# Hybrid encoder trunk on one core: unit 0's opening reordered, three pieces of VectorE work moved to GpSimd, the score mask to TensorE

**Profile.** The page is one execution under the profiler, slowest core; times in us unless marked ns, Lnnn a source line. Parts: engine busy times, 40 slices in busy tenths (PEclk is TensorE's granted clock), DMA queues, the critical chain, the costliest instruction groups (busy, mean ns, idle before and its releaser), DMA issues. The chain is left out here.

```text
span 1685.0 us, 18075 instructions
## 1 busy us (share of the span) xinstructions
PE 1334.8 (79%) x5530; PEld 768.2 (46%) x5530; DVE 1342.9 (80%) x3353; ACT 406.1 (24%) x984; POOL 1131.6 (67%) x1043
## 2 busy tenths in 40 slices
PE   7987989789897399887987788987978937756657
PEld 6667644346474174454474363444545412222222
DVE  8948999985778898996768899996668888687663
ACT  5422223233111212324120321322221122001010
POOL 1005776787765876777667676777777777777773
PEclk9989899898899699988999989999999969989899
DMA  9369999999999999999999999999999999999997
GB/s 288 123 209 365 409 406 404 388 351 377 406 406 400 366 385 405 407 363 356 397 404 410 403 405 406 407 367 375 392 405 409 409 410 409 409 410 409 409 410 312
DMA packets 202148, 639.62 MB, mean 380 GB/s; under 512 B 22667, under 2 KB 39941, under 8 KB 202053
## 3 DMA queue, kind: packets, MB, share of 16 engines
q0 software_dynamic: 147728, 537.72, 81.7%
q1 hardware_dynamic: 49628, 99.92, 16.2%
q10 hardware_dynamic: 4696, 0.83, 0.2%
HBM read 637.35 MB, written 1.05 MB: 379 GB/s over the span
## 5 line engine op out<-in xcount | busy, mean ns | idle before, releaser
L669 POOL DMA_INDIRECT arena<-in_peer_u_dram,expert x512 | 561.4, 1097 | 316.3 <-issue 133.0
L669 POOL DMA_INDIRECT arena<-in_peer_v_dram,expert x512 | 562.4, 1098 | 197.7 <-issue 137.2
L2726 PE MATMUL bank<-arena,diag 128*128 128x512 f32 x768 | 441.3, 658 | 220.6 <-DMA arena<-in_peer_v_dram,expert 154.0
L2011 DVE SCALAR_TENSOR_TENSOR arena<-arena,normed 128x1024 f32<-128x1024 f32 x364 | 435.1, 1225 | 60.6 <-DMA arena<-in_peer_u_dram,expert 55.6
L2729 PE MATMUL bank<-arena,diag 128*128 128x512 f32 x768 | 419.8, 630 | 0.0
L2726 PEld LDWEIGHTS bank<-arena,diag 128*128 128x128 f32 x768 | 137.8, 204 | 418.8 <-issue 363.9
L2729 PEld LDWEIGHTS bank<-arena,diag 128*128 128x128 f32 x768 | 156.7, 204 | 205.5 <-issue 205.5
L2009 DVE SCALAR_TENSOR_TENSOR arena<-arena,bank 128x1024 f32<-128x1024 f32 x148 | 177.0, 1219 | 80.7 <-DMA arena<-in_peer_u_dram,expert 80.1
L1158 ACT ACTIVATE diag<-ident,weight 128x128 f32<-128x128 f32 x384 | 130.8, 392 | 237.9 <-DVE weight L2028 138.3
L2022 DVE SCALAR_TENSOR_TENSOR x<-arena,weight,x 128x1024 f32<-128x1024 f32 x96 | 123.4, 1285 | 19.7 <-DMA arena<-in_peer_v_dram,expert 18.1
L2102 PEld LDWEIGHTS bank<-h_cm,wring 128*128 128x128 f32 x768 | 92.9, 199 | 11.5 <-issue 6.2
(11 more groups left out here) (494 smaller groups left out, 1523.9 us busy)
## 6 DMA issues: line engine op xcount, KB each, us to landing
wring<-in_w_in_dram SPq DMA_DIRECT2D x40, 1024.0 KB, 11.6
wring<-in_peer_w_q_dram SPq DMA_DIRECT2D x25, 1024.0 KB, 12.5
wring<-in_w_out_dram SPq DMA_DIRECT2D x16, 1024.0 KB, 10.8
arena<-in_peer_u_dram,expert POOLq DMA_INDIRECT x512, 12.4
arena<-in_peer_v_dram,expert POOLq DMA_INDIRECT x512, 14.0
arena<-in_peer_w_q_dram SPq DMA_DIRECT2D x7, 1024.0 KB, 10.4
wring<-in_w_in_dram SPq DMA_DIRECT2D x4, 512.0 KB, 14.5
x<-in_x_dram SPq DMA_DIRECT2D x2, 512.0 KB, 6.6
```

Source lines behind the costliest of these rows:

```text
L669: nc.gpsimd.indirect_dma_start(out=rows[g % RING], out_offset=None, in_=tables[kind], in_offset=bass.IndirectOffsetOnAxis(ap=expert[:, n % ...
L2011: ins = stt(row, row, 1.0, hb, ALU.mult, ALU.mult, accum_out=dots[:, slot:slot + 1])
L2726: half = mm(bank[6][:, :], d, row[:, 0:512], start=first, stop=end)
```

**Starting point.**

| what | value |
|---|---|
| median of 3 runs | 1686.82 us (1686.65 to 1690.89) |
| the profiled execution: time, span | 1686.79 us, 1685.0 us |
| busy share: TensorE, VectorE, ScalarE, GpSimd | 79%, 80%, 24%, 67% |
| chain of waits that ended last | DMA 7%, of it the two expert tables 4% and 4% |
| GpSimd in 0 to 130 us | memset 128x1024 0.95 to 0.98 us; memset 128x128 0.28 us; idle from 30 us on |
| granted TensorE clock, 90 to 100 us; 100 to 110 us; the other 10 us stretches to 130 us | 0.63; 0.85; 1.00 |

**Task.**

```python
h = rms_norm(x, norm_mix[l]); cols = h @ w_in[l]
# differential attention, per block of 128 queries
s = jnp.einsum('bqhmd,bkhmd->bhmqk', q, k) * scale
s = jnp.where(k_chunk[None, :] <= q_chunk[:, None], s, -jnp.inf)     # chunks of 64
p = softmax(s); a = p[:, :, 0] - lam_full * p[:, :, 1]; o = rms_norm(a @ v, subln) * (1 - lam_init)
# S5: complex diagonal scan; input map scaled by coef
bbar_re = coef_re[..., None] * br - coef_im[..., None] * bi
bbar_im = coef_re[..., None] * bi + coef_im[..., None] * br
xr, xi = associative_scan(abar, bbar @ u); y = xr @ c_re - xi @ c_im + d_skip * u; GLU; rms_norm
# RWKV-7: delta rule over tokens, per head; bonus = sum(r * k * r_k) * v
S = S * w_t + sa * b_t + v_t * k_t
x = x + concat(y_A, y_B, y_C) @ w_out[l]
# PEER: top 16 of 128*128 experts in each of 8 heads
x = x + sum(gate * gelu(u_tab[expert] . h) * v_tab[expert])
```

**Patch.** The level masks are computed on GpSimd by compares (`is_lt`) instead of shifts, the S5 input map is made there too, and so are the masked levels 2 to 5 of unit 0. For every unit the score mask becomes a product of a row of ones with a row of -1e30, added by TensorE into the score bank, and VectorE's memset goes. In unit 0 alone, `right_side` goes before `level_product(5)` on TensorE and `o_length` before `s5_output`; on VectorE `s5_scan(1)` goes before `right_side`, `inverted("o")` before `s5_skip`, and the bonus products from `products()` to behind `attended()`.

```diff
 # GpSimd
+            def level_masks():
+                pool.wait_ge(st_pos, 1)
+                for k in range(LEVELS):
+                    own.add(PS(level[:, k, :], xi[:], float(1 << k), -2.0, ALU.is_lt, ALU.mult))
+                    own.add(PS(below[:, k, :], xi[:], float(2 << k), None, ALU.is_lt))
+                pool.wait_ge(s_pool, own.count)
+                own.add(PT(level[:, :, :], level[:, :, :], below[:, :, :], ALU.add))
+                pool.wait_ge(s_pool, own.count)
+                PT(lower0[:], lower0[:], level[:, 0, :], ALU.mult).then_inc(st_fill, 1)
+                pool.wait_ge(st_fill, 2)
 ...
+            def input_map():
+                pool.wait_ge(st_pos, 2)
+                pool.wait_ge(s_b, 16 * B_LOADS)
+                crb, cib = (s5p[:, i, :].unsqueeze(2).broadcast_to([P, 16, GCH]) for i in (3, 4))
+                own.add(PT(b_t[:, 0], crb, b_raw[:, 0], ALU.mult))
 ...
+                        ins = PT(dst, b_t[ps_, 2 * ri].rearrange("p (a b) c -> p a b c", b=4),
+                                 b_t[ps_, 2 * ri + 1].rearrange("p (a b) c -> p a b c", b=4), op)
 ...
+                ins.then_inc(st_bd, 1)
+            def masked_levels():
+                pool.wait_ge(masked, 1)
+                pool.wait_ge(ms_ok, 1)
+                for k in range(2, LEVELS):
+                    if k > 2:
+                        pool.wait_ge(pr_ps, k - 2)
+                    PT(ms[k % 2][:, :, :], mT[:, :, :], level[:, k:k + 1, :].broadcast_to([P, HEADS, P]), ALU.mult).then_inc(ms_ok, 1)
+                    pool.wait_ge(ms_ok, k)
+            level_masks()
+            input_map()
+            masked_levels()
 # ScalarE: o_scaled() split off from o_roots(), called just before it
 # VectorE
 ...
                 def score_max(pairs):
-                    for m in range(2):
-                        ins = V.memset(banks[m][0:CHUNK, :, kv - CHUNK:kv], -1e30)
-                    own.add(ins)
-                    dve.wait_ge(s_dve, own.count)
 ...
                 def products():
-                    tt(rw["rp"][:, :, :], rr, rw["ep"][:, :, :], ALU.mult)
-                    own(tt(rw["k2"][:, :, :], rw["k2"][:, :, :], rr, ALU.mult))
-                    for b in range(2):
-                        ins = ts(rw["rk"][:, b, :], rw["k2"][:, b, :], col("rw_r_k", layer, b), None, ALU.mult)
-                    own.add(ins)
+                    own.add(tt(rw["rp"][:, :, :], rr, rw["ep"][:, :, :], ALU.mult))
+                    if n:
+                        bonus_products()
 ...
                     decay()
-                    setup_input()
-                    level_masks()
+                    dve.wait_ge(st_fill, 2)
                     products()
                     inverse_begun()
                     rest_masked()
                     qk_sums()
-                    next_level(2)
                     qk_normed()
-                    next_level(3)
                     s5_turn(0)
-                    next_level(4)
                     s5_scan(0)
                     lambdas()
                     score_max((0, 1))
-                    next_level(5)
                     s5_turn(1)
                     combined(0)
                     combined(1)
+                    s5_scan(1)
                     right_side()
-                    s5_scan(1)
                     s5_back_re()
                     carried()
                     s5_back_im()
                     outputs_begun()
+                    inverted("o")
                     s5_skip()
-                    inverted("o")
                     attended()
+                    bonus_products()
                     outputs()
 # TensorE
 ...
-                            last = mm(score_banks(n, (hp,), m)[:, j, :], qT[ms_, 2 * hp + j, :], kT[ms_, 2 * hp + j, 0:kv], start=True, stop=True)
+                            dst = score_banks(n, (hp,), m)[:, j, :]
+                            mm(dst, qT[ms_, 2 * hp + j, :], kT[ms_, 2 * hp + j, 0:kv], start=True, stop=False)
+                            last = mm(dst[:, kv - CHUNK:kv], head_ones[0:1, :], eps[0:1, 2:3].broadcast_to([1, CHUNK]), start=False, stop=True)
 ...
                     level_update(4)
+                    right_side()
                     level_product(5)
-                    right_side()
                     level_update(5)
 ...
                     solve_lower()
-                    pe.wait_ge(z_ok, 2)
+                    o_length()
                     s5_output()
-                    o_length()
                     spread("o")
                     outputs()
```

More of the change, by code:

```diff
@@ L267, in build_program @@
         small = sb("small", [P, 64])
-        eps = sb("eps", [P, 2])
+        eps = sb("eps", [P, 3])
         cum = sb("cum", [P, 2, P + 1])
@@ L307, in build_program @@
         ti, pi, xi = (work[:, P * i:P * i + P].bitcast(I32) for i in range(3))
-        shift = work[:, 3 * P:3 * P + LEVELS].bitcast(I32)
         above = rows[8][:, LEVELS * P:LEVELS * P + P].bitcast(I32)
-        mask_i = rows[8][:, 0:LEVELS * P].bitcast(I32).rearrange("p (a b) -> p a b", b=P)
+        below = rows[8][:, 0:LEVELS * P].rearrange("p (a b) -> p a b", b=P)
         def scratch(at, shape):
@@ L633, in _ @@
             own.add(nc.gpsimd.memset(eps[:, 1:2], RW_EPS))
+            own.add(nc.gpsimd.memset(eps[:, 2:3], -1e30))
             own.add(nc.gpsimd.iota(ti[:], pattern=[[1, P]], base=0, channel_multiplier=0))
@@ L637, in _ @@
             pool.wait_ge(st_iota, 1)
-            own.add(nc.gpsimd.iota(shift[:], pattern=[[1, LEVELS]], base=0, channel_multiplier=0))
             own.add(nc.gpsimd.memset(u4[:], 0.0))
@@ L645, in _ @@
             pool.wait_ge(st_fill, 1)
+            PT, PS = nc.gpsimd.tensor_tensor, nc.gpsimd.tensor_scalar
+            def level_masks():
[8 more added lines that the diff above has]
+                pool.wait_ge(st_fill, 2)
             chunk_used(pool, 0, "bc1")
@@ L651, in _ @@
             pool.dma_start(lam_raw[:, :], A["da_lambda"].rearrange("l a b -> (l a b)").unsqueeze(0).broadcast_to([P, 512])).then_inc(s_lam, 16)
+            def input_map():
[3 more added lines that the diff above has]
+                own.add(PT(b_t[:, 0], crb, b_raw[:, 0], ALU.mult))
+                own.add(PT(b_t[:, 1], cib, b_raw[:, 1], ALU.mult))
+                own.add(PT(b_t[:, 2], crb, b_raw[:, 1], ALU.mult))
+                own.add(PT(b_t[:, 3], cib, b_raw[:, 0], ALU.mult))
+                pool.wait_ge(s_pool, own.count)
+                for ri, op in ((0, ALU.subtract), (1, ALU.add)):
+                    for q in range(2):
+                        ps_ = slice(64 * q, 64 * q + 64)
+                        dst = bd[ps_, :, ri, :].rearrange("p a (b c) -> p a b c", c=32)[:, :, :, 16 * q:16 * q + 16]
+                        ins = PT(dst, b_t[ps_, 2 * ri].rearrange("p (a b) c -> p a b c", b=4),
+                                 b_t[ps_, 2 * ri + 1].rearrange("p (a b) c -> p a b c", b=4), op)
+                        if ri + q < 2:
+                            own.add(ins)
+                pool.wait_ge(s_pool, own.count)
+                ins.then_inc(st_bd, 1)
[10 more added lines that the diff above has]
+            masked_levels()
             tables = [A[name].rearrange("l e d -> (l e) d") for name in ("peer_u", "peer_v")]
@@ L862, in o_squares, with o_scaled, o_roots @@
                     act.wait_ge(o_sq_ok, n + 1)
-                def o_roots():
+                def o_scaled():
                     own.add(A_(normed[:, n % 2, 512:1024], bank[3][:, :], ACT.Copy, scale=subln[:, layer:layer + 1]))
                     act.wait_ge(s_act, own.count)
+                def o_roots():
                     act.wait_ge(oss_ps, n + 1)
@@ L1005, in first @@
                     solved(1)
+                    o_scaled()
                     o_roots()
@@ L1205, in masks @@
                 own.add(ts(head_ones[:], above[:, :], 0.0, None, ALU.is_equal))
[L1207 to L1214, removed]
             def vectors():
@@ L1265, in setup_factors @@
                 own(tt(ci, ci, tmp, ALU.subtract))
[L1266 to L1276, removed]
-                dve.wait_ge(s_dve, own.count)
[L1278 to L1286, removed]
+                tt(ci, ci, den, ALU.mult).then_inc(st_pos, 1)
+                dve.wait_ge(st_pos, 2)
             def lambda_sums():
@@ L1445, in decay, with bonus_products @@
                     dve.wait_ge(cum_ok, n + 1)
+                def bonus_products():
+                    own(tt(rw["k2"][:, :, :], rw["k2"][:, :, :], rr, ALU.mult))
+                    for b in range(2):
+                        ins = ts(rw["rk"][:, b, :], rw["k2"][:, b, :], col("rw_r_k", layer, b), None, ALU.mult)
+                    own.add(ins)
                 def products():
```

**Estimate beforehand.** From about 130 us the DMA engines were taken as the bound, so an earlier end of unit 0 moves the kernel's end equally. Gains of 1 + 3.4 + 1 = 5.4 us gave 1681.5 us, range 1677 to 1686.

**Outcome.** New time over old: 1.009, so slower.

The changed kernel takes 1704.71 us (1698.45 to 1709.0, 8 runs), the kernel before 1688.97 us (1686.65 to 1691.84, 10 runs): a ratio of 1.009, 95% interval 1.0075 to 1.0105. It is slower by about 15.7 us. The profiled execution of the changed kernel took 1703.14 us, its span is 1701.3 us.

What follows compares the result with a forecast made beforehand.

Steps and rivals of the forecast that it cites:

- the score mask gives back an estimated 0.6 us in 8 small products: Unit 0 on TensorE before 80 us: the added mask products cost 0.6 us of the waits saved there.
- the change acts before the first gather: Whole kernel: only unit 0's opening changes, and its earlier end moves the kernel's end by the same amount.
- 1 us by 80 us: Unit 0 on TensorE: waits for VectorE before token turns and Q/K turns shrink, less the mask's cost; about 1 us gained.
- The strongest rival: Unit 0: GpSimd needs four times its fill time, TensorE waits about 8 us, end near 1690 us; chance of slower 0.07.
- the 36 us predicted: GpSimd in unit 0: the S5 input map ends near 36 us, ahead of the turns at 41.5 us.
- The order: Unit 0 behind 80 us: head lengths fill TensorE's idle time and VectorE ends the S5 scan 2 us earlier; 3.4 us.
- 1 us for the clock behind it: Unit 0 around the spread, granted clock 0.63 in 90 to 100 us: less idle before it gives back an estimated 1 us.
- twice the fill time per element: GpSimd in unit 0: its work was priced at twice per element of a 128x1024 fill, which took 0.95 us.

**Why the prediction was wrong.**

**The main cause.** The score mask as 1-row products on TensorE costs the whole of the loss. Put alone into the kernel before, it gave 1705.02 us (ratio 1.0088); with it taken out of the changed kernel and all else kept, 1686.19 us (ratio 0.9993). The changed kernel took 1704.71 us, the kernel before 1688.97 us. Within the change the mask products cost 1704.71 - 1686.19 = 18.5 us.

**The step that failed** is the term "the score mask gives back an estimated 0.6 us in 8 small products". The prediction names no row for it; 0.6 us is half of what the eight score products took before (16 records in 1.19 us, 0.074 us apart), as if 1-row products of half as many columns followed their neighbours in the same way. They do not: the eight score and eight mask products took 7.20 us. With mask products of 64 rows in the same rows of the array, as many and as wide, they took 2.54 us, and the kernel 1687.65 us. At full clock a score product, a mask product and the two changes took 0.42 + 0.36 = 0.78 us; without changes the four records took 4 x 0.079 = 0.32 us. That leaves (0.78 - 0.32) / 2 = 0.23 us for a change. The Trainium skill, "TensorEngine Tiling (Array Packing)", Tiling Modes, says that changing the tiling mode drains TensorE. The traces agree as far as a pause stands at every change; that these 0.23 us are such a drain is not shown by a run.

The kernel before had a place with such a change, a 64-row product ahead of products of 32 rows. Its two records took 32.72 - 32.31 = 0.41 us, as long as a score product ahead of a mask product:

```profile
32.31 0.48 PE L2227 MATMUL bank<-rw_lora,lora_w 64*128 64x128 f32 x2
32.72 0.37 PE L2225 MATMUL bank<-rw_lora,lora_w 32*128 32x128 f32 x1
```

**What the stretch did behind itself.** In the three traces with alternating 1-row products in unit 0 the granted clock fell to 0.50 by the end of the stretch; in the traces of the kernel before, with the memset put back, with the 64-row products and with the new order alone it was 1.00 from 70 to 80 us. The three groups behind the stretch took 86.40 - 80.62 = 5.78 us, against 3.68 us with the memset put back. With the stretch's own 6.0 us that is 8.1 us by then. Not all of it lasts: from the first score to the first gather were 68.5 us in the trace of the changed kernel (141.89 - 73.42) and 62.0 us with the memset put back (133.31 - 71.31), where the granted clock was 0.83 from 90 to 100 us. In the time the kernel with the mask products in unit 0 alone took 1694.86 us, 8.7 us more than with none.

**The later units.** The prediction priced the mask in unit 0 only ("the change acts before the first gather"), though the change puts the products into every unit: for the others the term stood at nothing, without a reason. Taking them out of units 1 to 3 gave back 9.9 us. In unit 2 four score and four mask products took 759.61 - 756.51 = 3.10 us, and four score products alone 0.65 us. How these become 9.9 us is read from waits and not shown by a run of its own: VectorE, whose program is in order, waits longer for the scores and the probabilities of unit 2, so it frees its gathered rows later, and GpSimd, which needs their buffers, waited 4.48 us in unit 2 and 4.48 us in unit 3. VectorE's waits from 730 to 830 us, changed kernel first (line waited for: us, times, longest):

```profile
DVE small_a L1441 <- ACT wring L884: 11.8, 2, 7.9
DVE small_a L1432 <- PE bank L2226: 6.6, 2, 4.6
```

and the kernel before:

```profile
DVE small_a L1420 <- ACT wring L836: 9.5, 2, 6.3
DVE bank L1406 <- PE bank L2202: 2.8, 1, 2.8
```

That is 18.4 us of waiting instead of 12.3 us.

**GpSimd's part.** The prediction expected 1 us by 80 us from TensorE's two waits for VectorE, 1.1 us before the token turns and 0.9 us before the Q/K turns. They did not shrink; they read 1.34 and 1.61 us. From the spread to the first score are 28.40 us in the changed kernel (73.42 - 45.02) and 28.43 us before (69.05 - 40.62), where the spread came 4.4 us earlier and VectorE was late for it. So the moves to GpSimd gained nothing on TensorE's path, and beside the other traces in which the spread came later they cost something there: all four traces with them have 28.40 us and the wait of 1.61 us, while the order alone has 27.58 us and 0.79 us, and the mask products alone 27.68 us and 0.89 us. Ahead of the Q/K turns VectorE's last product ran beside a masked level of GpSimd and took 1.37 us instead of 0.29 us. VectorE did start its products as soon as the spread was there, but it then stood waiting for TensorE (2.02 us before the first masking), so most of what was taken from it was not the limit. The strongest rival, GpSimd at four times its fill time, so slow that TensorE waits for the input map, came half true. GpSimd's 128x256 products took 0.61 to 1.06 us, 2.6 to 4.5 times the 0.24 us of a fill of that size, and the map ended at 43.7 us, later than the 36 us predicted. But TensorE came to it only at 45.6 us, in a trace in which two projections ahead had run at the lower clock (see what stays open); in the kernel before it came to these turns at 41.55 us, where a map at 43.7 us would have been late by an estimated 2 us. With the order alone the kernel took 1683.13 us, with order and GpSimd 1686.19 us; the intervals of the two ratios, 0.9952 to 0.999 and 0.9977 to 1.0009, overlap, so whether the moves cost something in the whole time is not settled.

**The order.** This step was right. With the order alone the wait before the S5 output went from 2.06 to 0.38 us, and the head lengths fill the rest. The prediction gave 3.4 us for it and 1 us for the clock behind it, 4.4 us together; in the time the order alone is worth 0.29% (0.10 to 0.48%), about 4.9 us. Between the traces of the kernel before and of the order alone, the stretch from the scores to the first gather became 7.5 us shorter. About 3.2 us of that are waits (2.06, 0.72 and 0.82 us against 0.38 us). The S5 output, the lengths and the spread took 2.99, 1.87 and 2.08 us before, when the granted clock was 0.63 from 90 to 100 us, and 1.95, 1.05 and 1.16 us then, at 1.00: another 2.8 us.

**What stays open.** Two projections early in unit 0 took 7.13 us in the trace of before and 9.80 us in that of the changed kernel, at a granted clock of 0.50 from 34 to 40 us. They took 8.83 us with the mask products alone, which change nothing on TensorE ahead of them, and 10.07 us with the order alone, so neither GpSimd's work nor the mask is needed for it. Why the clock fell there in some traces was not tried. How much of the later units' 9.9 us goes through the two waits of GpSimd is open as well: with the 64-row mask products, where the kernel took 1687.65 us, one wait of 4.30 us stood in unit 2 of the profiled run, 1692.7 us.

**What to carry to other kernels.**

A matmul's price is not set by its columns alone. Here a 1-row product between products of 64 rows delayed both sides, by 0.23 us at each change. Not every change of the row count costs as much: in the kernel before, going from 128 rows to the 64 of the score products and back took about 0.1 us each time (the group ahead took 0.99 us up to the next start and the one behind 0.99 us, where the same groups elsewhere took 0.90 and 0.89 us). Look for a place in the trace where such products already alternate, and take the price from there; or keep the row count of neighbouring products the same (putting the odd ones together may also help, but no run here tried it). What was saved here was small, two memsets of VectorE of 0.27 us each in unit 0:

```profile
70.83 0.55 DVE L1406 MEMSET bank<- 64x256 f32 x2
```

And work moved onto an engine that the other units share is paid in each of them, so a change in every unit has to be priced in every unit.

**What the runs showed of the hardware.**

VectorE slows beside GpSimd. In the changed kernel a 128x128 product of VectorE began 0.04 us after a masked level of GpSimd and ended only when that was over, on the way to the Q/K turns; one of 128x512 that took 0.66 us before took 2.14 us. VectorE:

```profile
34.53 2.14 DVE L1339 TENSOR_TENSOR normed<-e_cos,e_sin 128x512 f32<-128x512 f32 x1
...
64.54 0.29 DVE L1605 TENSOR_TENSOR arena<-normed 128x128 f32<-128x128 f32 x1
64.86 1.37 DVE L1607 TENSOR_TENSOR arena<-normed 128x128 f32<-128x128 f32 x1
```

GpSimd, of the same kernel:

```profile
33.70 0.53 POOL L652 TENSOR_SCALAR arena<-work 128x128 f32<-128x128 int32 x1
34.31 1.81 POOL L654 TENSOR_TENSOR level<-level,arena 128x768 f32<-128x768 f32 x1
...
64.82 1.26 POOL L694 TENSOR_TENSOR work<-work,level 128x512 f32<-128x512 f32 x1 [5.72 <-PE bank L2362]
```

The Trainium skill, "GPSIMD Engine Reference", Specifications, says that GpSimd shares its SBUF interfaces with VectorE, with contention for VectorE instructions of two SBUF inputs; both slowed products are of that kind, and the traces agree.

GpSimd's masked level of 128x512 took 1.27 us against VectorE's 0.69 us, and its compares with one input took 0.53 to 1.02 us for 128x128. The prediction reckoned with twice the fill time per element, which is 0.95 us for the level and 0.24 us for a compare (from 0.95 us for a fill of 128x1024): too short for both.

The records of an engine that alternates row counts read as 100% busy while the clock falls, so the busy share did not warn of it; the step from one group to the next did.
